# RWKV-7 recurrence: heads kept by pair on token halves, pair-wise turning, chunk decay on r and kk, and pair groups in the serial chunks

## What was changed

Tokens-by-channels pieces of both heads of a pair now stand on the same partition half, p%2; the two heads take neighbouring slots of the free dimension (`at`). `turned` then turns both heads of a pair by one product with a whole 128x128 identity (or a 128x128 centering matrix with its two off-diagonal blocks zeroed): 8 products per group, 128 rows deep, 64 columns wide, 128 columns streamed. `Dg` goes away. The chunk decay is put on kk and r of the next chunk instead, in place, by eight GpSimd operations. The serial halves become pairs 0 to 3 and pairs 4 to 7, each with two PSUM banks of its own. Ahead of the two output passes of chunks 3 and 4 PE waits for the end of its own `out_state(4)`.

```diff
-        def tok(p, e):
-            return e ^ (p % 2)
+        def at(p, e):
+            return 2 * (p // 2) + e
...
+            for e in range(2):
+                one(g.memset(wide[HROWS[e], HROWS[1 - e]], 0.0), masks_ok)
...
-            pool.wait_ge(dg_bonus_ok, 2)
+            pool.wait_ge(dg_bonus_ok, 1)
...
+            own.done(last, gb_ok)
+            for c in range(1, NCH):
+                pool.wait_ge(grp_mm, G["KA", c] + 1)
+                for arr in (kk_a, r_a):
+                    last = g.tensor_tensor(arr[:, :, cs_(c)], arr[:, :, cs_(c)],
+                                           chunkdecay[:, :, c - 1:c].to_broadcast([P, PAIRS, CH]), ALU.mult)
             own.done(last, gb_ok)
...
-            heads = [(p, e, HROWS[e], HROWS[tok(p, e)]) for p in range(PAIRS) for e in range(2)]
+            heads = [(p, e, HROWS[e], HROWS[p % 2]) for p in range(PAIRS) for e in range(2)]
...
-                for p, e, rows, toks in heads:
-                    unit = wide[rows, rows] if kind == "TV" else Dg[rows, c, p, :]
-                    last = mm(quarter(b, p, toks), src[rows, p, cs_(c)], unit, start=True, stop=True)
+                for p in range(PAIRS):
+                    o = ps[HROWS[p % 2], b, (p // 2) * P:(p // 2 + 1) * P]
+                    last = mm(o, src[:, p, cs_(c)], (wide if kind == "TV" else ident)[:, :], start=True, stop=True)
...
-            pe.wait_ge(dg_bonus_ok, 1)
+            pe.wait_ge(masks_ok, 4)
...
-            by_y = [[h for h in heads if h[0] % 2 == y] for y in range(2)]
+            by_u = [[h for h in heads if h[0] // 4 == u] for u in range(2)]
-            def rhs_state(c, y):
-                pe.wait_ge(s_ok, 2 * c - 1 + y)
-                for p, e, rows, toks in by_y[y]:
-                    last = mm(quarter(0, p, toks), kk_a[rows, p, cs_(c)], S[(c - 1) % 2][rows, p, :], start=True, stop=True)
+            def rhs_state(c, u):
+                pe.wait_ge(s_ok, 2 * c - 1 + u)
+                if c == 1 and u == 0:
+                    pe.wait_ge(gb_ok, 2)
+                for p, e, rows, toks in by_u[u]:
+                    o = ps[toks, 2 * u + e, (p // 2 % 2) * CH:(p // 2 % 2 + 1) * CH]
+                    last = mm(o, kk_a[rows, p, cs_(c)], S[(c - 1) % 2][rows, p, :], start=True, stop=True)
...
-                for p, e, rows, toks in by_y[y]:
-                    last = mm(quarter(2, p, toks), XT[toks, c * PAIRS + p, :], (RHS if c else KAa[0])[toks, p, :], start=True, stop=True)
+                for p, e, rows, toks in by_u[u]:
+                    n = at(p, e)
+                    last = mm(ps[toks, 2 * u + 1, (4 + n % 4) * CH:(5 + n % 4) * CH], XT[toks, c * PAIRS + n, :],
+                              (RHS if c else KAa[0])[toks, n, :], start=True, stop=True)
...
+                for p, e, rows, toks in by_u[u]:
+                    o = ps[rows, 2 * u + p % 2, (2 + p // 2 % 2) * CH:(3 + p // 2 % 2) * CH]
+                    last = mm(o, b_a[toks, at(p, e), cs_(c)], U[c % 2][toks, at(p, e), :], start=True, stop=True)
...
-                return ps[HROWS[tok(p, (c - 1) % 2)], 6 + e, p * CH:(p + 1) * CH]
+                return ps[HROWS[(p + c - 1) % 2], 6 + e, p * CH:(p + 1) * CH]
...
-                        mm(out_at(c, p, e), both[c][1][toks, 0, p, :], v_a[toks, p, cs_(c)], start=False, stop=False)
+                        mm(out_at(c, p, e), both[c][1][toks, 0, at(p, e), :], v_a[toks, at(p, e), cs_(c)], start=False, stop=False)
...
             out_state(4)
+            pe.wait_ge(own_mm, own_at["out", 4])
...
-            for c in range(NCH - 1):
-                last = v.tensor_tensor(Dg[:, c, :, :], over(8, PAIRS), chunkdecay[:, :, c:c + 1].to_broadcast([P, PAIRS, CH]), ALU.mult)
-            last.then_inc(dg_bonus_ok, 1)
...
-                    v.tensor_tensor(of_parity(S[c % 2], y), of_parity(kept, y), quad(4 + y), ALU.add).then_inc(s_ok, 1)
+                    v.tensor_tensor(group(S[c % 2], y), group(kept, y), in_banks(y, 2), ALU.add).then_inc(s_ok, 1)
```

More of the change, by code:

```diff
@@ L1061, in quarter, with of_tokens @@
                 return ps[rows, b + p % 2, (p // 2) * CH:(p // 2 + 1) * CH]
+            def of_tokens(b, p, e):
+                return ps[HROWS[p % 2], b + e, (p // 2) * CH:(p // 2 + 1) * CH]
             def products(kind, c):
@@ L1067, in products @@
                     if c:
-                        o = ps[toks, b + p % 2, (p // 2) * P:(p // 2 + 1) * P].rearrange("p (a b) -> p a b", a=2)
+                        o = ps[toks, b + e, (p // 2) * P:(p // 2 + 1) * P].rearrange("p (a b) -> p a b", a=2)
                         last = mm(o, left[rows, p, cs_(c)], RA[rows, :, p, cs_(c)], start=True, stop=True)
                     else:
-                        last = mm(quarter(b, p, toks), left[rows, p, cs_(c)], kk_a[rows, p, cs_(c)], start=True, stop=True)
+                        last = mm(of_tokens(b, p, e), left[rows, p, cs_(c)], kk_a[rows, p, cs_(c)], start=True, stop=True)
                 last.then_inc(grp_mm, 1)
@@ L1080, in from_values @@
                     if kind == "RV":
-                        last = mm(quarter(b, p, toks), KAa[c][toks, p, :], v_a[toks, p, cs_(c)], start=True, stop=True)
+                        last = mm(of_tokens(b, p, e), KAa[c][toks, at(p, e), :], v_a[toks, at(p, e), cs_(c)], start=True, stop=True)
                     else:
-                        last = mm(quarter(b, p, rows), k_a[toks, p, cs_(c)], v_a[toks, p, cs_(c)], start=True, stop=True)
+                        last = mm(quarter(b, p, rows), k_a[toks, at(p, e), cs_(c)], v_a[toks, at(p, e), cs_(c)], start=True, stop=True)
                 last.then_inc(grp_mm, 1)
@@ L1176, in rhs_state, with solve @@
                 last.then_inc(rhs_mm, 1)
-            def solve(c, y):
+            def solve(c, u):
                 pe.wait_ge(x_act, NX[NLV[c] - 1, c] + 1)
                 if c:
-                    pe.wait_ge(rhs_ev, 2 * c - 1 + y)
-                for p, e, rows, toks in by_y[y]:
-                    last = mm(quarter(2, p, toks), XT[toks, c * PAIRS + p, :], (RHS if c else KAa[0])[toks, p, :], start=True, stop=True)
-                last.then_inc(u_mm, 1)
[L1186 to L1191, removed]
+                    pe.wait_ge(rhs_ev, 2 * c - 1 + u)
+                for p, e, rows, toks in by_u[u]:
+                    n = at(p, e)
+                    last = mm(ps[toks, 2 * u + 1, (4 + n % 4) * CH:(5 + n % 4) * CH], XT[toks, c * PAIRS + n, :],
+                              (RHS if c else KAa[0])[toks, n, :], start=True, stop=True)
+                last.then_inc(u_mm, 1)
@@ L1192, in state_u @@
+            def state_u(c, u):
+                pe.wait_ge(u_ev, 2 * c + u + 1)
+                for p, e, rows, toks in by_u[u]:
+                    o = ps[rows, 2 * u + p % 2, (2 + p // 2 % 2) * CH:(3 + p // 2 % 2) * CH]
+                    last = mm(o, b_a[toks, at(p, e), cs_(c)], U[c % 2][toks, at(p, e), :], start=True, stop=True)
                 last.then_inc(s_mm, 1)
             def out_at(c, p, e):
-                return ps[HROWS[tok(p, (c - 1) % 2)], 6 + e, p * CH:(p + 1) * CH]
+                return ps[HROWS[(p + c - 1) % 2], 6 + e, p * CH:(p + 1) * CH]
@@ L1220, in out_u @@
                     if p % 2 in ys:
-                        last = mm(out_at(c, p, e), both[c][0][toks, 0, p, :], U[c % 2][toks, p, :], start=False,
+                        last = mm(out_at(c, p, e), both[c][0][toks, 0, at(p, e), :], U[c % 2][toks, at(p, e), :], start=False,
                                   stop=(p >= (0, PAIRS, PAIRS - 2, PAIRS - 1, PAIRS - 1)[c]))
@@ L1240, in _ @@
                 if c == 0:
+                    pe.wait_ge(x_act, len(NX))
                     out_open()
@@ L1744, in two_banks @@
                 return ps[:, b:b + 2, 0:4 * CH].rearrange("p y (q i) -> p y q i", q=4)
-            act.wait_ge(dg_bonus_ok, 2)
+            act.wait_ge(dg_bonus_ok, 1)
             for c in range(NCH):
@@ L1752, in _ @@
                     act.wait_ge(grp_mm, g + 1)
-                    A(by_parity(dst[:, :, cs_(c)]), two_banks(2 * (g % 4)), ACT.Copy).then_inc(grp_act, 1)
+                    A(dst[:, :, cs_(c)], ps[:, 2 * (g % 4), :].rearrange("p (n i) -> p n i", n=PAIRS), ACT.Copy).then_inc(grp_act, 1)
                 for kind, n, dst in (("RV", c - 1, KAa[c - 1]), ("KV", c - 1, k_a[:, :, cs_(c - 1)])) if c else ():
@@ L1791, in _ @@
                     act.wait_ge(u_mm, 2 * c + y + 1)
-                    A(of_parity(U[c % 2], y), quad(2 + y), ACT.Copy).then_inc(u_ev, 1)
+                    A(U[c % 2][:, 4 * y:4 * y + 4, :], ps[:, 2 * y + 1, 4 * CH:8 * CH].rearrange("p (n i) -> p n i", n=4), ACT.Copy).then_inc(u_ev, 1)
                 if c == 3:
@@ L2298, in gated, with group, in_banks @@
                     own.done(v.tensor_tensor(o, o, bonus[:, hs, toks], ALU.add), y_ok)
-            def of_parity(v_, y):
-                return by_parity(v_)[:, y, :, :]
+            def group(v_, u):
+                return by_parity(v_)[:, :, 2 * u:2 * u + 2, :]
```

(4 more changed lines are left out.)

7 lines of the change are left out of this document (3 added, 4 removed).

## The computation

```python
aa = -kk;  bb = kk * a_h;  decay = exp(-exp(w))
def step(S, inp):
    r_t, w_t, k_t, v_t, a_t, b_t = inp
    sa = einsum('bhvk,bhk->bhv', S, a_t)
    S = S * w_t[:, :, None, :] + sa[..., None] * b_t[:, :, None, :] + v_t[..., None] * k_t[:, :, None, :]
    return S, einsum('bhvk,bhk->bhv', S, r_t)
```

## Where the time went without the edit

| what | value |
|---|---|
| median of three runs | 1642.09 us (1641.05 to 1643.26) |
| the profiled execution | 1641.22 us, span 1639.3 us |
| PE, DVE, ACT, POOL busy | 98%, 76%, 60%, 6% of the span |
| groups of products | 517.3 to 546.9 us of the span |
| levels | 546.9 to 591.1 us |
| serial chunks | 591.1 to 612.8 us |
| outputs of chunks 3 and 4 | 612.8 to 619.4 us |

### One profiled run, no edit

How to read it: one execution, slowest core, us unless ns; L and a number is a source line. 1 busy time by engine, 2 the same in 40 slices (tenths; PEclk the granted TensorE clock), 3 DMA queues, 4 the chain that set the end, 5 groups by cost and what they waited for, 6 DMA issues and landing times.

```text
span 1639.3 us, 27733 instructions
## 1 busy us (share of the span) xinstructions
PE 1612.4 (98%) x11475; PEld 1385.2 (84%) x11475; DVE 1251.4 (76%) x1181; ACT 979.6 (60%) x992; POOL 103.9 (6%) x152
## 2 busy tenths in 40 slices
PE   9999999999998989999999999999999999999998
PEld 7889999999787985888888888888888888888887
DVE  5665655535686655888988988888898988898998
ACT  5765434431433333777677676777776767776766
POOL 3473000001003100000000000000000000000000
PEclk9999999999999999999999999999999999999999
DMA  8115555543440006699999999999999999999996
GB/s 286 53 53 183 177 180 181 174 142 102 155 147 10 4 4 244 222 380 373 370 348 352 375 360 373 370 348 357 364 363 378 365 345 359 368 366 374 368 361 222
DMA packets 191616, 432.67 MB, mean 264 GB/s; under 512 B 10051, under 2 KB 11075, under 8 KB 191492
## 3 DMA queue, kind: packets, MB, share of 16 engines
q1 hardware_dynamic: 191452, 430.82, 73.3%
q10 hardware_dynamic: 40, 0.08, 0.0%
HBM read 429.82 MB, written 1.05 MB: 263 GB/s over the span
## 4 chain that ended last, share of the span: by engine, by line
PE 94%; DVE 3%; ACT 2%; issue 1%; POOL 0%; DVEq 0%; ACTq 0%; POOLq 0%
PE ps L1391 18%; PE ps L1393 18%; PE ps L1392 18%; PE ps L722 6%; PE ps L724 6%; PE ps L723 6%; PE ps L974 4%; PE ps L1269 2%; PE ps L1415 1%; PE ps L1124 1%; PE ps L1139 1%; PE ps L984 1%; PE ps L660 1%; PE ps L1344 1%; DVE arena L2241 0%
## 5 line engine op out<-in xcount | busy, mean ns | idle before, releaser
L2427 DVE TENSOR_TENSOR wsplit<-raw_w,wsplit 128x2048 fp32r<-128x2048 f32 x336 | 751.6, 2287 | 77.8 <-ACT wsplit L1842 77.8
L1842 ACT ACTIVATE wsplit<-raw_w 128x2048 fp32r<-128x2048 f32 x336 | 625.1, 1918 | 59.6 <-PE ps L1393 59.6
L1391 PE MATMUL ps<-wsplit,xsplit 128*128 128x512 f32 x896 | 354.4, 396 | 0.2 <-DVE wsplit L2427 0.2
L1393 PE MATMUL ps<-wsplit,xsplit 128*128 128x512 f32 x896 | 349.6, 390 | 0.0
L1392 PE MATMUL ps<-wsplit,xsplit 128*128 128x512 f32 x896 | 348.8, 389 | 0.0
L1393 PEld LDWEIGHTS ps<-wsplit,xsplit 128*128 128x128 f32 x896 | 168.1, 188 | 36.0
L1391 PEld LDWEIGHTS ps<-wsplit,xsplit 128*128 128x128 f32 x896 | 168.3, 188 | 33.8 <-DVE wsplit L2427 0.9
L1392 PEld LDWEIGHTS ps<-wsplit,xsplit 128*128 128x128 f32 x896 | 168.5, 188 | 33.1
L1391 PE MATMUL ps<-wsplit,hsplit 128*128 128x512 f32 x448 | 175.1, 391 | 0.0
L1392 PE MATMUL ps<-wsplit,hsplit 128*128 128x512 f32 x448 | 174.4, 389 | 0.0
L1393 PE MATMUL ps<-wsplit,hsplit 128*128 128x512 f32 x448 | 174.4, 389 | 0.0
(11 more groups left out here) (412 smaller groups left out, 2236.4 us busy)
## 6 DMA issues: line engine op xcount, KB each, us to landing
raw_w<-in_moe_w_gate SPq DMA_DIRECT2D x114, 1024.0 KB, 6.9
raw_w<-in_moe_w_up SPq DMA_DIRECT2D x112, 1024.0 KB, 7.8
raw_w<-in_moe_w_down SPq DMA_DIRECT2D x112, 1024.0 KB, 7.1
ffn_raw<-in_ffn_w_up SPq DMA_DIRECT2D x14, 1024.0 KB, 5.1
ffn_raw<-in_ffn_w_gate SPq DMA_DIRECT2D x14, 1024.0 KB, 5.1
ffn_raw<-in_ffn_w_down SPq DMA_DIRECT2D x14, 1024.0 KB, 5.1
ffn_raw<-in_attn_w_qkv SPq DMA_DIRECT2D x6, 1024.0 KB, 11.7
ffn_raw<-in_attn_w_o SPq DMA_DIRECT2D x4, 1024.0 KB, 11.0
```

The costliest lines, as they stand in the source:

```text
L1391: mm(o, x_[0], w_[0], start=first_, stop=False)
L1393: return mm(o, x_[1], w_[0], start=False, stop=last_)
L1842: A(wsplit[:, m % NRING, 0, :], raw_w[:, m % NRAW, :], ACT.Copy).then_inc(w_hi, 1)
L2427: v.tensor_tensor(wsplit[:, m % NRING, 1, :], raw_w[:, m % NRAW, :], wsplit[:, m % NRING, 0, :].bitcast(F32), ALU.subtract).then_inc(w_lo, 1)
```

## Expected

PE alone bounds levels and outputs; chains through PE and DVE bound groups, with ACT serial chunks. Terms +0.1 - 0.4 + 0.6, -0.26, +0.25 + 3.52 gave +3.8 us, 1645.9; 8 in 10 range 1641.8 to 1650.0.

## Measured

Run time stayed within half a per cent, up by 0.30%.

| | median (runs) | ratio to before, 95% interval |
|---|---|---|
| before | 1641.92 us (8) | |
| changed | 1646.65 us (8) | 1.0030 (1.0019 to 1.0040) |

A forecast was written before the change was run, and what follows sets the result against it.

The forecast's parts named there:

- Outputs of chunks 3 and 4: Two output passes, each piece worked alone at 55 ns per product: +1.84 and +1.68 us, plus +0.25 for the new wait.
- rival C: Output passes: weight loads don't hide on one piece, +7.0 us on top, 1652.9 us; chance 0.06.
- A: Rival, output passes: one piece doesn't queue, next product at 29 ns; sum +0.6 or less, 1642.5 us; chance 0.08.
- Turning by pair: Groups: 16 slower products instead of 32, about 5 us more PE work, nearly all in PE's waits; +0.1 us (0 to 0.5).
- The gain for issue: Groups: fewer instructions shorten PE's issue stalls of 0.21 and 0.65 us on the chain; half taken, -0.4 us (0 to -0.9).
- Chunk decay on GpSimd: Groups: eight POOL operations, 9.1 us, delay a DVE operation of chunk 4 on the chain; +0.6 us (0 to 1.1).
- D: Rival, groups: POOL keeps DVE out until all eight operations end, levels start some 4 us later, 1650 us; chance 0.10.
- Pair groups in the serial chunks: Serial chunks: halves on four pieces save 1.20 us, `out_values` of chunks 1 and 2 costs 0.94; -0.26 us (0 to -0.9).
- Levels: The 44.2 us stretch, PE alone 99% busy: no change; a move there would show the prediction wrong.

The follow-up runs named there:

- e1: Changed kernel with products of chunks 3 and 4 taken in turn in each output pass, so two pieces alternate; 1642.4 us, ratio 0.9997.
- e3: Kernel before, only the product order of the two output passes changed so each piece gets its 16 instructions at a stretch; 1645.23 us, ratio 1.0018.
- e12: Kernel before, unchanged, profiled a second time; 1641.42 us in one timed run.
- e6: Changed kernel with GpSimd's decays held back until DVE has done with the groups; 1644.32 us in one timed run.
- e4: Changed kernel with turning by pair taken back: 32 products per group on 64x64 pieces, without the decay; 1647.13 us, ratio 1.0028.
- e7: Changed kernel turning head by head on 64x64 pieces, with GpSimd's decays also held back behind the groups; 1645.86 us in one timed run.
- e5: Changed kernel once more, unaltered; 1645.77 us, ratio 1.0025.
- e10: Changed kernel with output passes split by parity of pair plus head and chunks in turn, a repeat of e2; 1640.0 us, ratio 1.0002.
- e2: Changed kernel with output passes split by parity of pair plus head, chunks 3 and 4 in turn, so four pieces alternate; 1641.25 us, ratio 0.9990.
- e8: Changed kernel with the crossed output passes of e2 and the late GpSimd decays of e6 together; 1640.65 us, ratio 1.0001.
- e9: Changed kernel with output pass 0 in runs of 16 instructions on one piece, pass 1 in runs of 8; passes 3.33 and 2.62 us, outputs 9.10 us.
- e11: Changed kernel with crossed output passes and late GpSimd decays, a repeat of e8; 1639.99 us, ratio 1.0001.

## Looking back

### Why the prediction was right

It gave 1645.9 us and slower as the likeliest; 1646.65 was measured, and 1645.8 in the repetition. Step by step, in its own names:

- **Outputs of chunks 3 and 4**: right, and nearly the whole effect. Forecast +1.84, +1.68 and +0.25, 3.77 together; measured from start to start +1.90, +1.85 and +0.28, the 4.04 of the table (10.53 against 6.49). The pitch on one piece is 58 ns, not the 55 that I had scaled from 256 columns. The first pass of before I had read short, 1.68 us from the modelled end of `out_state`; from its first start it is 1.79. The wait was priced right: from the first instruction of `out_state` to that of `out_values` 1.21 us (613.08 to 614.29), against 0.93 before (613.73 to 614.66).
- The rule on weight loads from the Trainium skill ("TensorE: Matmul & The Clock Gate", "The mechanism") would by my estimate have given twice the pitch, about 110 ns on one piece. The passes at 58 ns don't show that, so rival C falls. Its argument, that a load of 64 columns leaves nothing spare, fails as well: the loads of the passes last 134 ns on average in the trace, and still the products start every 58. A falls with e1 and e3; by its own 29 ns it would have cost +0.2 in the passes, not +0.3.
- **Turning by pair**: the price was right (0.92 us for a group of 16 with its changes of mode, three groups 2.77; I had 0.85 + 0.17 and 2.7), and that PE's waiting for DVE would swallow it. What I didn't see is that it uses all of the slack, so that PE becomes the bound. The gain for issue, -0.4, isn't confirmed. For the groups as a whole I had +0.3; the one pair of profiles gives -0.31 (29.28 against 29.59). But the chain of before held a third stall in the groups that I had left out, 0.40 us at 543.98, and neither that one nor the 0.65 of the earlier trace rows is in e12 and e3, where the kernel before needs 28.7 to 28.8 us. Against those the groups lose 0.5. The stalls wander between groups and levels, which together took 73.2 to 73.8 us in three profiles of the old layout and 72.3 to 73.8 in six with the changed groups. So neither gain nor loss is shown here.
- **Chunk decay on GpSimd**: the collision is there, with the operation I named, but costs 0.2 (e6), not 0.6, so this term was three times too large. L2263 of chunk 4 met the end of a decay (0.90 us, +0.21); L2266, which I hadn't counted, took +0.68 but lies off the chain, since PE was the bound. My 0.6 would have been too small had PE been faster: about 1 in e4 against e7. D falls: DVE got in between the decays.
- **Pair groups in the serial chunks**: -0.11 instead of -0.26. `out_values` of chunk 1 takes 0.82 us on the chain as foreseen (0.94). What ate the rest is a stall for issue in chunk 2, just ahead of the `rhs_state` that DVE waits for:

```profile
604.13 0.70 PE ps L1236 x24
604.83 0.81 issue
605.64 0.34 PE ps L1236 x4
```

The same stall of 0.81 us stands in the same place in e1, e5 and e10, which have 21.64 to 21.67 us; it lasts 0.54 us in e2, e6, e8, e9 and e11, and these have 21.37 to 21.44, down to -0.38. No kernel tried this step alone, so its share is read from traces only.
- **Levels**: I saw no cause for a change there, and the pair of profiles shows none (44.11 against 44.19). Over all profiles it is less clear: 44.2 to 44.8 us in three of the old layout (mean 44.5), 43.0 to 44.5 in eleven of the new one (mean 43.5), with the same products. No kernel here was made to explain that microsecond, and I had named a move of the levels as a sign of being wrong; it stays open.

So the mechanism of the outputs is shown, and it carries the sum. That the small terms also came out small is partly luck: they add up to +0.04 in the forecast (+0.1 - 0.4 + 0.6 - 0.26), to -0.5 in the profile beside the one before, and to +0.1 beside e12, and none of them was found at its forecast size. The four stretches gave +3.5 of the measured 4.9 (3.1 to 6.6), the time outside the span 0.2; what is left is not shown to be the change's.

### What to carry to other kernels

For small products that fill a part of the array, write down the piece (contracted half, written half) of each product in program order: the time of a PE-bound row is set by how many pieces come in turn among close neighbours, not by how many instructions there are. A change of layout that puts both heads of a pair on one half must be followed through every loop that splits by parity, and mending the order of a loop (e1, e2) is cheaper than giving up the layout, though here it only gave back the loss: no kernel was shown to beat the one before. When an engine's idle time is spent on a new cost, look at what becomes the bound there, since the next cost (here GpSimd's) is then worth something else.

### What was not expected of the hardware

- A change of piece lets about 0.18 us of work overlap, three instructions of 58 ns: the first three on the next piece begin beside the last three on the one before, ahead of their turn in the program. Within a pass one instruction starts each 15 ns on four pieces in turn (e2), each 30 on two (e1), each 58 on one.
- GpSimd's operations with two SBUF inputs and VectorE's held each other up (0.69 us became 0.90 to 2.51); a GpSimd operation with one SBUF input and a value per partition (L649) didn't delay them.
- The same program stalls for issue elsewhere or for longer from one execution to the next: 0.65 us at 540.07 in the earlier trace rows, none there in e12; 0.54 us in chunk 2 of e2, 0.81 at the same place in e10, the same kernel.
- The gathers after the routing run at 1.2 GHz in some executions (granted clock 0.52, 5.33 us) and at 2.4 in others (1.00, 3.83 us), and for one kernel, the one before, took 3.83 us in one execution and 4.60 in another. What decides it was not found.
